# Moving a 128-byte index buffer ahead of the high weights in on-chip memory

**Trace summary.** One profiled execution on the slowest core, in us unless ns is written; L12 is line 12 of the kernel. 1 busy time (PEld: TensorE's weight loads), 2 busy tenths in 40 slices (PEclk: granted clock), 3 DMA queues, 4 the chain that ended last, 5 costly groups with the idle time before them and its releaser, 6 DMA issues.

```text
span 1837.0 us, 25067 instructions
## 1 busy us (share of the span) xinstructions
PE 1467.5 (80%) x10432; PEld 999.4 (54%) x10432; DVE 711.7 (39%) x1256; ACT 589.5 (32%) x1007; POOL 35.7 (2%) x40
## 2 busy tenths in 40 slices
PE   6999996656666565666656667999999999999998
PEld 4787941111111121111111123999999999999997
DVE  4457610000000000000000000997985998478764
ACT  6444510000000000000000001677575776465654
POOL 0000200000000000000000000000000000000101
PEclk9999897887778888887878878999999999999999
DMA  9565799999999999999999999657553755555330
GB/s 398 221 245 229 287 383 423 428 428 428 428 428 428 429 428 429 428 428 429 428 429 428 428 428 427 233 200 194 187 188 117 262 195 186 184 172 172 138 138 24
DMA packets 53266, 573.55 MB, mean 312 GB/s; under 512 B 4928, under 2 KB 15424, under 8 KB 16576
## 3 DMA queue, kind: packets, MB, share of 16 engines
q1 hardware_dynamic: 47440, 563.10, 75.5%
q10 hardware_dynamic: 5744, 9.28, 1.5%
HBM read 568.04 MB, written 4.33 MB: 312 GB/s over the span
## 4 chain that ended last, share of the span: by engine, by line
PE 52%; DMA 41%; DVE 3%; ACT 3%; issue 1%; SPq 0%; ACTq 0%; DVEq 0%
PE bank L1644 51%; DMA ring<-in_w_up 14%; DMA ring<-in_w_gate 13%; DMA ring<-in_w_down 13%; ACT work L2121 1%; DMA ring<-in_dense 1%; ACT weights_high_rounded L2121 1%; DVE ring_rounded L2437 1%; DMA ring<-in_w_ada 1%; DVE ring_rounded L2448 0%; ACT L2121 0%; DVE work_rounded L2360 0%; ACT squares L2121 0%; PE bank L2077 0%; DVE rstd L884 0%
## 5 line engine op out<-in xcount | busy, mean ns | idle before, releaser
L1644 PE MATMUL bank<-ring,work 128*32 128x512 f32 x3008 | 479.2, 772 | 300.3 <-DMA ring<-in_w_up 128.8
L1644 PEld LDWEIGHTS bank<-ring,work 128*32 128x32 f32 x3008 | 93.6, 126 | 649.0 <-DMA ring<-in_w_up 209.5
L2121 ACT ACTIVATE work<-bank 128x512 f32<-128x512 f32 (+3 forms) x152 | 72.9, 492 | 1000.6 <-PE bank L1644 664.1
L2437 DVE TENSOR_TENSOR ring_rounded<-ring,weights_high_rounded 128x1024 fp32r<-128x1024 f32 x208 | 252.5, 1219 | 83.8 <-ACT weights_high_rounded L2121 83.7
L2121 ACT ACTIVATE weights_high_rounded<-ring 128x1024 fp32r<-128x1024 f32 x244 | 254.0, 1050 | 45.3 <-PE bank L1644 44.7
L2691 DVE TENSOR_TENSOR work<-work,bank 128x512 f32<-128x512 f32 x16 | 16.5, 1030 | 588.5 <-PE bank L1644 588.5
L1644 PE MATMUL bank<-h_high_rounded,weights_high_rounded 128*128 128x256 f32 x1264 | 189.0, 288 | 1.8 <-ACT h_high_rounded L2121 1.8
L1644 PE MATMUL bank<-h_high_rounded,ring_rounded 128*128 128x256 f32 x1264 | 178.7, 282 | 2.4 <-DVE ring_rounded L2448 2.4
L1644 PE MATMUL bank<-h_normed_rounded,weights_high_rounded 128*128 128x256 f32 x1264 | 175.4, 279 | 0.0
L1644 PEld LDWEIGHTS bank<-h_high_rounded,weights_high_rounded 128*128 128x128 f32 x1264 | 164.2, 188 | 13.3 <-issue 6.6
L1644 PEld LDWEIGHTS bank<-h_high_rounded,ring_rounded 128*128 128x128 f32 x1264 | 161.8, 189 | 3.0 <-DVE ring_rounded L2448 2.8
(11 more groups left out here) (269 smaller groups left out, 1211.6 us busy)
## 6 DMA issues: line engine op xcount, KB each, us to landing
ring<-in_w_gate SPq DMA_DIRECT2D x63, 2048.0 KB, 16.3
ring<-in_w_down SPq DMA_DIRECT2D x63, 2048.0 KB, 16.2
ring<-in_w_up SPq DMA_DIRECT2D x61, 2048.0 KB, 16.5
ring<-in_dense SPq DMA_DIRECT2D x60, 2048.0 KB, 8.4
ring<-in_w_ada SPq DMA_DIRECT2D x12, 2048.0 KB, 13.5
work<-in_w_up SPq DMA_DIRECT2D x3, 1024.0 KB, 14.6
bias_diagonals<-work SPq DMA_DIRECT2D x2, 1536.0 KB, 14.4
ring<-in_dense SPq DMA_DIRECT2D x2, 1024.0 KB, 18.7
```

Source lines behind the costliest of these rows:

```text
L1644: return nc.tensor.matmul(o, lhsT, rhs, start=start, stop=stop)
L2121: return nc.scalar.activation(o, i, f, **kw)
L2437: v.tensor_tensor(as_r(w), w, w_high[:, buffer, :], ALU.subtract).then_inc(s.w_low, 1)
```

**Starting point.**

| What | Value |
|---|---|
| median of 3 runs | 1838.11 us (1836.57 to 1840.1) |
| the profiled execution's own time | 1838.78 us |
| its span | 1837.0 us |
| TensorE matmul busy | 1467.5 us (80%) x10432 |
| TensorE weight load busy | 999.4 us (54%) |
| VectorE busy | 711.7 us (39%) |
| ScalarE busy | 589.5 us (32%) |
| chain that ended last | PE 52%, DMA 41%, DVE 3%, ACT 3% |

**Task.**

```python
def _expert_choice_ffn(h, w_router, b_router, w_gate, w_up, w_down):
    ...
    gate, idx = lax.top_k(jnp.swapaxes(aff, 1, 2), cap)
    xs = jax.vmap(lambda hb, ib: hb[ib])(h, idx)
    a = jnp.einsum('becd,edf->becf', xs, w_gate)
    u = jnp.einsum('becd,edf->becf', xs, w_up)
    y = jnp.einsum('becf,efd->becd', jax.nn.silu(a) * u, w_down) * gate[..., None].astype(h.dtype)
    ...
def reference(...):
    x = first_block(...)
    x = second_block(...)
    return third_block(...)
```

**Change tried.** The buffer `topk_index` (128 bytes in each partition) is allocated ahead of `weights_high` and no longer behind `h_high`. The buffers between the two places, `weights_high`, `behind_weights` and `h_high`, each start 128 bytes later; all others stay where they were. No instruction, wait or size changes. Starting addresses modulo 256 bytes:

| Buffer | before | after |
|---|---|---|
| `ring` (low weights) | 128 | 128 |
| `weights_high` | 0 | 128 |
| `h_normed`, `squares`, `work` | 192 | 192 |
| `h_high` | 64 | 192 |

```diff
         sm = sb("small", [P, 844])
+        idx_u = sb("topk_index", [EXPERTS, CAP], U32)
         w_high_plain = sb_split("weights_high", [P, HIGHS, KT * P])
         w_high = rounded["weights_high"]
         sb("behind_weights", [P, 16])
         HH_plain = sb_split("h_high", [P, KT, SEQ])
         HH = rounded["h_high"]
-        idx_u = sb("topk_index", [EXPERTS, CAP], U32)
```

**Estimate beforehand.** The prediction took TensorE to bound the dense layers and the DMA to pace the experts' stage. It summed 1838.1 us minus about 1 us for h_high, with nothing for the high weights, to 1837 us, range 1831 to 1845.

**After the run.** Run time stayed within half a per cent, up by 0.32%.

The kernel after the change takes 1844.05 us (median of 11 runs, 1841.18 to 1847.28), the kernel before it 1838.09 us (11 runs, 1834.3 to 1840.1). The ratio is 1.0032, with a 95% interval of 1.0023 to 1.0042: slower by about 6 us. (The ratios in this document are estimated from all runs of both kernels, and can differ a little from the quotient of the two medians.)

What follows compares the result with a forecast made beforehand.

Steps and rivals of the forecast that it cites:

- the change can act only through the rate at which buffers are read: Whole kernel: no instruction is touched, so only an engine reading or writing the moved buffers at another rate could matter.
- a change of the rate in the dense layers goes straight into the end: Dense layers, bound by TensorE, busy 120.00 of 120.00 us: any change per matmul would go straight into the end.
- the place of the high weights: Weights operand of the matmuls, 0 against the ring's 128: no steady difference in either direction, put at nothing.
- the sample for `work`: 552 matmuls of work and few others in 80 us, about 117 ns each, against 116 ns in 110 us.
- The place of h_high: Moving operand in some 2500 matmuls: worth at most 2 ns each, 0 to 4 us, about 1 us in the sum.
- The rival: VectorE's subtraction, 1219 ns per unit: 10% more would starve TensorE, about 1846 us; slower by over 0.2%, chance 0.25.

**Why the prediction was wrong.**

**What held.** The forecast said that the change can act only through the rate at which buffers are read, and that a change of the rate in the dense layers goes straight into the end, as TensorE is busy there for 120.00 of 120.00 us. The first held: no instruction changed, and the kernel lost 6.0 us (1838.09 to 1844.05 us). The second held in the main: runs of 646, 1,744 and 264 matmuls of the chain that ended last take 0.60, 0.73 and 0.80 us longer, and behind the experts' stage the trace is 4.1 us longer in all, where the distances between matmuls would give 5.8. Waits for other engines take up the rest.

**The step that failed** is the one that put the place of the high weights (0 before, 128 after, where the ring's low weights lie too) at nothing. This is the main cause of the whole outcome. With the high weights moved alone from 0 to 128 (the two buffers swapped to make room) the kernel took 1844.75 us against 1838.4, as much as the change. The dense matmuls of 256 columns follow each other at a quick pace of 113.4 ns or a slow one of 117.8 ns; before, 32% were quick and the mean was 116.4 ns, after the change 2% and 117.7 ns. 1.3 ns times about 5,450 matmuls is 7 us, of which the waits absorb a part.

**Why it failed: what was read.** The forecast compared the durations of single matmuls (277 to 281 ns), which overlap, in two stretches of the trace, and 110 us of 945 matmuls with 80 us of some 680. A difference of 4 ns in a distance of 116 hides in that. The feed-forward's second half, taken as the sample for `work`, was also the longest stretch where the kernel before runs at the slow pace throughout (0.95 us per eight matmuls); the last attention layer multiplies the same buffers at 0.90 us per eight and was not looked at. And the forecast took the price of a place as something that each buffer has for itself: it compared products from weights at 0 with products from weights at 128 inside one kernel where the two alternate. The same operands ran at both paces, and a pace was kept over many units, so such a comparison cannot show what happens when both lie at 128.

**The place of h_high was mis-sized, and does not add up.** It was put at 0 to 4 us of gain, about 1 us in the sum. With `h_high` moved alone (64 to 192, the high weights at 0) the kernel took 1831.88 us, 6.5 us less, with 64% of the dense matmuls at the quick pace. With the high weights at 128 the same move is worth nothing that can be told: 1844.75 us without it, 1844.05 and 1845.95 us with it. The change thus throws away the gain of one half by the other.

**The rival was the wrong one.** The way to a slower kernel was said to be VectorE's subtraction, which after the change reads both operands at the same place modulo 256. It takes 1219 ns before and after. Its price was also too high: the 44 subtractions in 120 us take 53.59 us, a tenth more is 5.4 us, and VectorE had 3.6 us free there, so that TensorE would have lost some 1.8 us in 120 and not 5. The measured 1844.05 us lies inside the stated 1831 to 1845 us, but the forecast was a gain and this a loss. The range was that wide because no row showed high weights at 128, so it left room for what happened; no term of the forecast led there.

**What a page says.** The Trainium skill, TensorE: Matmul & The Clock Gate, section "Step-by-step: what each phase is for", says that the weight load and the moving operand have separate read ports of SBUF, the on-chip memory, so that loading the next weights takes no read bandwidth from the running matmul. If nothing else counted, one would expect the place of the weights not to matter to the running matmul. Here it does: 113.4, 117.8 or 120 ns from start to start for the same pair of instructions, by where the weights begin modulo 256 bytes, at a granted clock of 1.00 (2.4 GHz) in these stretches. No run here shows what inside TensorE or SBUF makes the difference.

**What stays open.** "Different from the ring" is not the rule: high weights at 64 (1848.64 us) and at 192 (1844.64 us), the ring at 128 and the moving operands at 192, are as slow or slower. With high weights and ring at 0 and 128 in either order the quick pace is reached, and a shift of everything by 128 bytes leaves nearly all of the dense layers as they were (192.92 against 192.93 us for 1,640 matmuls), so there the distances between the buffers count and not the place of one for itself. The moves tried were of 64, 128, 192 and, with the high weights alone, 8,320 bytes (32 times 256 and 128); that the places repeat with 256 bytes and not with a larger power of two was not tested. What decides which of two paces a run of matmuls takes up, and why even in the best kernel only 64% are quick, was not settled. It is not chance from run to run: two traces of the changed kernel have 99.7% of the distances behind the experts' stage within 2 ns. But with everything shifted, 96 matmuls of the second block took 10.88 us where the kernel before needs 11.31, with the same distances between the buffers. What ran ahead, or what other engines do in on-chip memory at the time, may decide; neither was tried.

**What to carry to other kernels.**

Where TensorE streams weights and moving operands without a gap, the start of a buffer in SBUF modulo 256 bytes is a setting to be tried, one buffer at a time: here the best and the worst placing of the high weights, with the ring at 128 and all moving operands at 192, were 1831.88 and 1848.64 us (the kernel before took 1838.4 and 1838.53 us beside them). Try both halves of a move apart, since they did not add up. Judge them by the distance between the starts of successive matmuls in long runs without a wait, not by the duration of a matmul, and sample every stage.

**What the runs showed of the hardware that was not expected.**

- A stream of 128x128 weight loads and 128x256 matmuls has several steady paces at the same granted clock of 1.00: 113.4, 117.8 and 120 ns, and it can stay at either of the first two over many units for the same operands at the same places. What makes it take one or the other is open.
- With the ring's blocks at 0 in place of 128 modulo 256 bytes, the stage that is bound by the DMA moved 431 in place of 429 GB/s and took 839.2 in place of 845.3 us. The Trainium skill, DMA: Bandwidth & Descriptors, section "How a descriptor splits into AXI transactions", says that a descriptor that does not start at a multiple of 256 bytes begins with a transaction whose bytes ahead of the start still cost beats; the direction agrees with the trace. But the sentence speaks of bytes that are fetched, and what moved here is the place that the DMA writes to. That this is the cause was not tried apart, since the shift moved the other buffers too.
